# WKV solve: the third group's blocks laid in VectorE's solve buffer, behind the second group's solve, with two shares of the second group moved ahead of the first Z and T

## What was changed

The third group's layout is written into VectorE's own solve buffer `w_` instead of `kv`. Since the second group's solve uses that buffer, the layout moves from ahead of the second group's share 1 to behind its share 9, both ahead of the eviction of Z of tile 2. ScalarE's wait ahead of the first V is dropped. Shares 1 and 2 of the second group go ahead of the evictions of the first Z and of the first T; shares 3 to 8 stay ahead of the second PO's eviction. The turn back of the third group moves from ahead of Z of tile 6 to ahead of TT of tile 6. GpSimd reads and writes `w_` in its three preparing operations.

```diff
-             ("PO", 0): tuple((0, n) for n in range(5, 10)) + ((1, LAY), (1, 0)),
-             ("PO", 1): ((BY_POOL, LAY),) + tuple((1, n) for n in range(1, 9)), ("Z", 2): ((1, 9),), ("Z", 6): ((BY_POOL, BACK),)}
+             ("PO", 0): tuple((0, n) for n in range(5, 10)) + ((1, LAY), (1, 0)), ("Z", 0): ((1, 1),), ("T", 0): ((1, 2),),
+             ("PO", 1): tuple((1, n) for n in range(3, 9)), ("Z", 2): ((1, 9), (BY_POOL, LAY)), ("TT", 6): ((BY_POOL, BACK),)}
...
-        u_pool = kv[:, 0:2, :].rearrange("p n w -> p (n w)").rearrange("p (i k) -> p i k", k=QB)
...
-            v, w = v_pool[:, :, :], w_pool
+            v, w, u = v_pool[:, :, :], w_pool, w_[:, :, :]
...
-            pool.tensor_scalar(v, u_pool.rearrange("p i k -> p k i"), back, None, ALU.mult).then_inc(prepared, 1)
+            pool.tensor_scalar(v, u.rearrange("p i k -> p k i"), back, None, ALU.mult).then_inc(prepared, 1)
             pool.wait_ge(prepared, 3)
-            pool.tensor_scalar(u_pool, u_pool, forth, None, ALU.mult).then_inc(prepared, 1)
+            pool.tensor_scalar(u, u, forth, None, ALU.mult).then_inc(prepared, 1)
             pool.wait_ge(prepared, 4)
-            pool.tensor_tensor(v, v, u_pool, ALU.add).then_inc(prepared, 1)
+            pool.tensor_tensor(v, v, u, ALU.add).then_inc(prepared, 1)
...
-                if x == "V" and c == 0:
-                    act.wait_ge(prepared, 5)
...
-                dst = u_pool if gr == BY_POOL else u_at(gr)
+                dst = w_ if gr == BY_POOL else u_at(gr)
```

## The program it belongs to

```python
def wkv7_scan(r, w, k, v, kk, a, s0):
    def step(s, inp):
        rt, wt, kt, vt, kkt, at = inp
        sa = jnp.einsum('dbhij,dbhj->dbhi', s, -kkt)
        s = s * wt[..., None, :] + sa[..., None] * (kkt * at)[..., None, :] + vt[..., None] * kt[..., None, :]
        return s, jnp.einsum('dbhij,dbhj->dbhi', s, rt)
    ...
    s, y = lax.scan(step, s0, xs)
```

## Baseline

| what | value |
|---|---|
| median of 3 runs | 1061.35 us (1058.24 to 1062.91) |
| the profiled execution: time, span | 1061.31 us, 1059.5 us (core 1; the cores 1041.5 to 1059.5) |
| TensorE busy | 843.7 us, 80% |
| VectorE busy | 654.7 us, 62% |
| ScalarE busy | 373.1 us, 35% |
| GpSimd busy | 267.8 us, 25% |
| TensorE, 662 to 682 us | 6.42 of 20 us busy, granted clock 0.71 |
| TensorE, 690 to 710 us | 17.22 of 20 us busy, granted clock 1.00 |
| VectorE, 690 to 710 us | 19.07 of 20 us busy |
| GpSimd, 690 to 710 us | 17.88 of 20 us busy |

### Profiler output for the unedited kernel

One profiled execution on the slowest core, in us unless ns is written; L12 is line 12 of the kernel. 1 busy time (PEld: TensorE's weight loads), 2 busy tenths in 40 slices (PEclk: granted clock), 3 DMA queues, 4 the chain that ended last, 5 costly groups with the idle time before them and its releaser, 6 DMA issues. The chain is left out here.

```text
span 1059.5 us, 17425 instructions; the slowest of 8 cores (1041.5 to 1059.5 us)
## 1 busy us (share of the span) xinstructions
PE 843.7 (80%) x7173; PEld 597.4 (56%) x7173; DVE 654.7 (62%) x968; ACT 373.1 (35%) x591; POOL 267.8 (25%) x308
## 2 busy tenths in 40 slices
PE   5859999979497967998991799486878875849995
PEld 2437777874253426776770544454637864328884
DVE  0547888613478874699995778893107353138885
ACT  1053333103333024686781002232413302046773
POOL 0261111000445340536453000592029200000000
PEclk9969999768898879999885678698999887879998
DMA  9623222253675051264416946435420134969980
GB/s 264 212 82 97 80 80 80 60 186 141 209 231 197 20 209 65 96 212 134 152 58 187 353 169 235 161 128 211 169 92 23 63 103 132 320 264 305 335 332 20
DMA packets 53727, 171.30 MB, mean 162 GB/s; under 512 B 3536, under 2 KB 25360, under 8 KB 44688
## 3 DMA queue, kind: packets, MB, share of 16 engines
q1 hardware_dynamic: 51920, 145.02, 41.2%
q10 hardware_dynamic: 1728, 25.17, 6.3%
HBM read 155.99 MB, written 14.19 MB: 161 GB/s over the span
## 5 line engine op out<-in xcount | busy, mean ns | idle before, releaser
L213 DVE TENSOR_TENSOR ff_w_lo<-fu_raw,ff_w_hi 128x2048 fp32r<-128x2048 f32 x33 | 75.4, 2292 | 11.3 <-ACT ff_w_hi L209 11.3
L293 PE MATMUL ada_ps<-ada_w,ada_wide 128*128 128x512 f32 x128 | 62.5, 648 | 23.8 <-DMA ada_w<-in_w_ada 23.8
L136 PE MATMUL cv_ps<-h_hi,cv_w_hi 128*128 128x512 f32 x160 | 65.6, 410 | 12.7 <-POOL h_lo L428 11.3
L209 ACT ACTIVATE ff_w_hi<-fu_raw 128x2048 fp32r<-128x2048 f32 x33 | 63.2, 1917 | 17.4 <-PE ff_pu L2269 12.2
L586 DVE SCALAR_TENSOR_TENSOR cv_acc<-cv_pad,vec,cv_acc 128x512 f32<-128x512 f32 (+1 forms) x96 | 65.7, 684 | 4.0 <-POOL cv_pad L492 1.1
L136 PE MATMUL cv_ps<-h_hi,cv_w_lo 128*128 128x512 f32 x160 | 63.8, 399 | 0.0
L136 PE MATMUL cv_ps<-h_lo,cv_w_hi 128*128 128x512 f32 x160 | 63.4, 397 | 0.0
L293 PEld LDWEIGHTS ada_ps<-ada_w,ada_wide 128*128 128x128 f32 x128 | 26.3, 210 | 56.5 <-issue 52.8
L136 PE MATMUL rw_pa<-h_hi,rw_w_hi 128*128 128x512 f32 x128 | 53.3, 416 | 4.5 <-DVE rw_w_lo L1410 4.5
L136 PE MATMUL rw_pa<-h_hi,rw_w_lo 128*128 128x512 f32 x128 | 52.0, 406 | 0.0
L136 PE MATMUL rw_pa<-h_lo,rw_w_hi 128*128 128x512 f32 x128 | 52.0, 406 | 0.0
(11 more groups left out here) (395 smaller groups left out, 2119.0 us busy)
## 6 DMA issues: line engine op xcount, KB each, us to landing
fu_raw<-in_w_gu SPq DMA_DIRECT2D x22, 1024.0 KB, 12.5
ada_w<-in_w_ada SPq DMA_DIRECT2D x8, 2048.0 KB, 12.9
wk_ring<-in_w_m ACTq DMA_DIRECT2D x8, 2048.0 KB, 9.5
rw_w<-in_w_rkv SPq DMA_DIRECT2D x8, 1664.0 KB, 8.4
cv_w_raw<-in_w_xbc SPq DMA_DIRECT2D x24, 512.0 KB, 3.6
fu_raw<-in_w_down SPq DMA_DIRECT2D x11, 1024.0 KB, 11.4
dt_z_w<-in_w_z SPq DMA_DIRECT2D x4, 2048.0 KB, 13.6
wk_ring<-in_w_ada ACTq DMA_DIRECT2D x4, 2048.0 KB, 8.7
```

What stands on the lines that cost most here:

```text
L136: last = pe.matmul(out, a[:, k, :], b[:, k, :], start=(k == 0 and n == 0), stop=(k == KD - 1 and n == len(terms) - 1))
L209: act.activation(hi[:, u % self.SLOTS_HI, :], self.raw[:, u % self.SLOTS_RAW, :], ACT.Copy).then_inc(self.high, 1)
L213: dve.tensor_tensor(lo[:, u % self.SLOTS_HI, :], self.raw[:, u % self.SLOTS_RAW, :], hi[:, u % self.SLOTS_HI, :].bitcast(F32), ALU.subtrac ...
L293: last = pe.matmul(self.ps[:, n % self.banks, :], self.wide[:, k, :], wt[:, k, :], start=(k == 0), stop=(k == KD - 1))
```

## On the chip

The edit saved 0.96% of the run time.

The changed kernel takes 1050.93 us (median of 9 runs, 1047.5 to 1058.26), the kernel before in the same runs 1062.49 us; the ratio is 0.9904, with a 95% interval of 0.9876 to 0.9933. By that ratio it is 10 us less (7 to 13); the two medians lie 11.6 us apart. The time lies within the range of the prediction.

What follows compares the result with a forecast made beforehand. VectorE was taken to set the pace; the second Z at 707.5 to 711 instead of 720.7 us gains 10 to 13 us, less 1 us disturbance, turn back neutral: minus 12 us, 1049.5 us, range 1043 to 1057.

Steps and rivals of the forecast that it cites:

- V is freed, and the PO product ends some 12 us earlier: TensorE, second PO product: X starts near 670, the product near 678, ending near 692 instead of 704.3, 12 us earlier.
- Shares 3 to 8 take some 15 us without GpSimd: VectorE, second group's solve: 38 operations take some 15 us without GpSimd solving beside them, instead of 25.5 us.
- The layout, now on the path, costs 3.1 us: VectorE, third group's layout, now behind the last share and ahead of the second Z: adds 3.1 us there.
- Share 1 fits into the idle time, share 2 delays T by 1.2 us: VectorE: share 1 fits 3.8 us idle ahead of the first Z; share 2 ends the T pair near 670.3, not 669.1.
- GpSimd's solve ends in time: GpSimd, third group: starting 35 us later and taking 51 us, it ends at 759, about 12 us before the far stage.
- The doubling that would have made the kernel slower: GpSimd's solve doubles beside VectorE's work, ending at 809, behind state joins at 784.5: about 1080 us; chance of slower 0.03.
- The 1 us set aside for its disturbance of the second Z and T: GpSimd, now solving during the second Z and T, disturbs them, worth 1 us.
- The turn back is about neutral: Third group's turn back, 4 us, moves from ahead of Z to ahead of TT: about neutral.

## Afterwards

### Why the prediction was right

It forecast a fall of 12 us, to 1049.5 us; the median fell by 11.6 us, from 1062.5 to 1050.9 us, a ratio of 0.9904 (0.9876 to 0.9933). The mechanism was right; that the size came so close is in part luck, as told below.

**Main cause.** Before the change two limits ended nearly together: the second PO product ended 44.3 us behind the first PO eviction, and VectorE was free to evict it at 48.6. ScalarE could not write the first V until GpSimd had read the third group's blocks out of the same buffer, and TensorE stood 14 us behind it. VectorE solved the second group while GpSimd solved the third, and its 38 operations of shares 3 to 8 took 25.5 us instead of 14.8. Freeing V alone brought the second Z forward by 1.6 us and holding back GpSimd's solve alone by 5.6 us, but both together, with the old order of layout and shares, by 11.8 us, and the time then fell by 1.3% (by 0.9% to 1.7%), no less than with the change itself. The change lays the third group only when the second is solved, so it does both at once: 12.5 us to the second Z, of which 11.4 us are left at the end of the cores.

**"V is freed, and the PO product ends some 12 us earlier": nearly right, by errors that cancel, which is luck.** It was forecast to start 18.7 us behind the first PO eviction and to end at 32.7; in the mean it starts at 19.1 and ends at 33.6 (30.3 and 44.3 before), 10.7 us earlier. X was forecast at 10.7 and starts at 9.3 in the mean: the forecast was read from core 1, where the T pair ended at 9.9 before the change and not at 9.1 as in the mean, and share 2 delayed it by less than forecast. The prediction took the old time from the V evictions to the product, which holds X, R and W after a long idle time: TensorE's granted clock there (682 to 690 us, core 1) was 0.66, between its levels of 1.2 and 2.4 GHz, and X to the product took 8.0 us. Now TensorE comes to X hardly interrupted, the clock is 1.00 (667 to 671 us), and X to the product needs only 6.4 us where the idle time told next is small. What this gave was more than taken back by 3.1 to 4.4 us of idle time within R, which the prediction did not have: X to the product took 9.8 us in the mean. Behind that idle time the granted clock was 0.50 (675 to 678.5 us, core 7), and the product took 14.5 us in the mean instead of 14.0.

**That idle time is TensorE's supply of instructions, held up by the weight loads.** With the two loads of 2 MB for the PO product cut to 64 of 4096 columns it shrank to 0.5 to 1.8 us on the eight cores, and the second Z came 3.9 us earlier. It stands ahead of the same instruction of TensorE on every core, with the full loads as with the small ones, and it ends 1.25 to 1.58 us behind the end of a 16,384-byte packet of the DMA queue that the profile calls "instruction". With the full loads this packet starts 0.7 to 2.1 us after TensorE has stopped, with the small ones 0.6 to 1.8 us before. Before the change the same loads ran while TensorE waited for V and were through at 675.9 us, 6.4 us ahead of X (core 1), so nothing of it was seen. The Trainium skill, page "Runtime: NRT & Kernel Launch", section "Instruction fetch mechanics", says that each engine's instructions are fetched in blocks of 16 KiB over a DMA queue of its own, at a cost that is mostly hidden. The packets of this case's trace agree with the size and the queue of its own; the cost was not hidden here but 3.1 to 4.4 us.

**"Shares 3 to 8 take some 15 us without GpSimd": right, 14.8 us.** It was read from the first of these operations (0.42 us at width 247), which ran at full speed (0.41 us now), against the mean of 0.67 us. Operations of the same width took 0.36 us alone and 0.68 us beside GpSimd's loop. The Trainium skill, page "SBUF — State Buffer", section "Who interferes with whom", states the rule that a VectorE instruction with two SBUF inputs contends with a GpSimd instruction that reads SBUF; both loops are of that kind, and the traces agree.

**"The layout, now on the path, costs 3.1 us": right.** From the PO eviction to the second Z it is 14.4 us now and 11.1 us with both parts and the old order (12.0 us before, where GpSimd still ran beside it); on core 7 the layout itself takes 3.2 us. In return the PO eviction no longer waits for the shares (33.7 us behind the first one, with the product's end at 33.6), where it came at 37.7 us with both parts and the old order. The two effects leave 0.7 us.

**"Share 1 fits into the idle time, share 2 delays T by 1.2 us": right, and without effect.** The T pair ends 9.7 us behind the first PO eviction in the mean, and 8.9 us with both shares put back ahead of the second PO's eviction. With them put back VectorE was still done 5.2 us before the product, and the second Z came at 48.6 instead of 48.1 us: TensorE, let go earlier, waited longer for its instructions.

**"GpSimd's solve ends in time": right.** It ended at 754.3 us (forecast 759), since it too runs faster without VectorE's solve beside it: 46.3 us instead of 51.7. The doubling that would have made the kernel slower did not come (its price was added up wrongly: an end at 809 us, against state joins at 784.5, adds 24.5 us to the 1061 us of before and gives 1086 us, not 1080); GpSimd was idle for 19.5 us before its next work. The 1 us set aside for its disturbance of the second Z and T was not needed there: the pair of Z evictions took 1.24 us (1.29 before, each on the slowest core).

**"The turn back is about neutral": not contradicted.** From GpSimd's first state join to the end a core took 271.0 us before and 271.6 us after in the mean. It was not tried by itself. Where the 1.1 us between 12.5 us in the stretch and 11.4 us at the end went is open; it is less than the cores differ among themselves.

### What to carry to other kernels

Where two waits end at nearly the same point, the worth of taking one away is small (here 1.6 and 5.6 us) and both together are worth more than the sum (here 11.8 us); compute each chain to the point where they meet before crediting either. Two engines that solve side by side may each pay for it: compare the time of one operation of equal size alone and beside the other, and run the less urgent one later if its result has slack. And when an engine's idle time is closed, ask what used to be hidden in it; here it was the supply of instructions behind large loads.

### What the runs showed of the hardware

- VectorE's tensor-by-tensor operation on 128 partitions and 192 elements took 0.36 us alone and 0.68 us beside GpSimd's operations of the same kind. GpSimd's chain of 62 operations and three preparing ones took 51.7 us beside VectorE's solve and 46.3 us behind it.
- TensorE stood idle for 3.1 to 4.4 us in the middle of a row of small products while 4 MB of weights were on their way, with the DMA engines fully busy (share 1.02 at 667 to 671 us), and for 0.5 to 1.8 us when almost nothing was loaded. The profile names no releaser for it ("issue"), but each time it ends 1.25 to 1.58 us behind the end of a 16,384-byte packet of the queue called "instruction".
- That queue moved 57 packets for 14,657 instructions of TensorE, 257 for each, and two stops in a row lay 257 instructions apart.
- With the 14 us of idle time gone, the granted clock between 662 and 682 us rose from 0.71 (core 1) to 0.83 (core 7).
